# Twelve of the sixteen contraction tiles of two output-projection units run between the pieces of the last head, with the product's scale taken from a bound

## The chip, the cores and the metric

The kernel runs on the eight cores of one Trainium2 chip. Every core runs the same program: it owns 64 of the 512 prompt tokens and one of the eight sample sequences, and recomputes the window and the history that its tokens need, so no core waits for another. The metric is the device time in microseconds of the slowest core.

## The reference

One step of a two-layer decoder. Layer 0 is gated linear attention with four heads (key width 256, value width 512 each), layer 1 a windowed softmax attention. What matters here is the end of layer 0: each head's output `o` is normalised, multiplied by its gate, and the product of all heads goes through one output projection.

```python
o, S = gla_recurrence(q, k, v, g, s0, chunk)
o = rmsnorm(o, onorm).reshape(B, L, GLA_VAL_DIM) * jax.nn.silu(gate)
return x + o @ w_out, S
```

`S` is returned for the prompt and for the sample, so both states of each head are outputs.

## The kernel before

Every engine runs a program of its own, written out by hand; the order of the lines is the order of the work, and semaphores tie the five together.

**Units.** The weights come as 60 units of 256 columns (2 MB each), 24 of them for the four heads (q, k, gate, v), units 24 to 31 for the output projection (`outa`), 32 to 35 for the shared keys and values, then layer 1. A unit is cut into jobs of 128 columns (or halves of those); a job is 48 matmuls: 16 contraction tiles, each as high x high, high x low and low x high in fp16. Splitting a unit's weights into a high and a low fp16 half needs its scale, and the scale needs the sum of the unit's squares. So a unit's path is: load (SP, line 434) in two halves of 1 MB; squares (ScalarE, `stat`, line 897); their sum (TensorE, `total`, line 492); scale (VectorE, lines 1257 to 1260); the high halves (line 1309 on VectorE for the first, line 909 on ScalarE for the second); the low halves (VectorE, line 1313). TensorE issues `total(u + 1)` ahead of the first job of unit u, so unit u does not start before the next unit is loaded and squared.

**SP** holds the loads in one list, in order, each waiting for its slot. Behind the load of unit 27 it stores head 3's two states (`states_out`, lines 439 and 441), which waits for VectorE to have written them, and the loads of unit 28 and all later units stand behind these stores.

**A head's end.** After its projections, a head goes through: the last two transposes of v (line 482), the history state (line 674, fp32), the outputs (lines 688 to 694, fp32, four columns of 128 values, two to a PSUM bank), the norm (line 701), the window state (lines 707 and 708), and the sample state (line 713). ScalarE copies the results (lines 1090, 1098, 1107), squares the outputs (1110) and makes the norm's factor (1116, 1118); VectorE multiplies by factor and gate (`output_gate`, lines 1446 and 1451) and updates the states (1458, 1463). For heads 0 to 2 these pieces lie between the jobs of the next head. For head 3 they follow each other with nothing between.

**The product.** The gated outputs `O` of all heads are themselves scaled and split into fp16 halves. Their scale comes from the sum of their squares (line 1152 on ScalarE, 744 on TensorE), so it waits for head 3's output gate. Then ScalarE makes the high part in four quarters of four tiles (line 1164), VectorE the low part (line 1501), and unit 24 starts quarter by quarter. The update of the residual with a finished job is line 1374; GpSimd makes the factor that it needs (`product_factor`, lines 1657 and 1659) and later the squares of the new residual (1685, 1688).

Of the kernel before, what the change touches and what calls it, by code (L numbers as in the profile page):

```python
# [138 lines left out]

HI_EXP = 0x7F800000  # L140
# [57 lines left out]
def build(nc, I, O_):  # L198
# [6 lines left out]
    with ctx:  # L205
# [17 lines left out]
        VC = sb("VC", [P, NVEC + 2 * KV + 1])  # L223
# [7 lines left out]
        OSUM = sb("OSUM", [P, 4])  # L231
        OG_SUMS = ((0, 2, 0), (2, 3, 1), (3, HEADS, 3))
# [84 lines left out]

        def vec(name, n, p0=0, p1=P):
            return VC[p0:p1, VEC[name] + n:VEC[name] + n + 1]

# [53 lines left out]
        x1_in, sq1_step, sq1_total, rs1_step = sem("x1_in"), sem("sq1_step"), sem("sq1_total"), sem("rs1_step")  # L374
        xo_ready, rs_own_ready = sem("xo_ready"), sem("rs_own_ready")
# [15 lines left out]
        def all_low(engine):  # L391

            engine.wait_ge(h_ready, NK - len(LOW_BY_DVE))
            engine.wait_ge(h_ready_dve, len(LOW_BY_DVE))

# [84 lines left out]
        def _(pe):  # L480
# [33 lines left out]
            def job(j):  # L514
# [3 lines left out]
                if j >= BANKS:  # L518
                    pe.wait_ge(*freed(j - BANKS))
# [5 lines left out]
                for k in range(NK):  # L525
                    if j == FIRST[u] and k in (0, NK // 2):
                        pe.wait_ge(w_ready, 2 * u + (2 if k else 1))
                    if j == FIRST[U_OUTA] and k % 4 == 0:
                        pe.wait_ge(oa_ready, k // 4 + 1)
# [6 lines left out]
                last.then_inc(proj_done, 1)  # L536

# [139 lines left out]
            def outputs(h):  # L677
# [5 lines left out]
                for pair in range(2):  # L683
                    for v in (2 * pair, 2 * pair + 1):
# [11 lines left out]
                    last.then_inc(o_done, 1)  # L696
# [40 lines left out]
            for s in range(6):  # L737
                finish(HEADS - 1, s)


            pe.wait_ge(og_sum, len(OG_SUMS))
            pe.wait_ge(att_kept, NLEV * HEADS)
            for n, (_, _, c) in enumerate(OG_SUMS):
                last = mm(XP[1][:, 0:1], ones[:], OSUM[:, c:c + 1], start=(n == 0), stop=(n == len(OG_SUMS) - 1))
            last.then_inc(og_total, 1)
            for u in range(U_OUTA, U_KV):
                for j in unit_jobs(u):
                    job(j)
                    if j == FIRST[U_OUTA] + 1:
                        sample_state(HEADS - 1)  # L750
                    elif j == LAST[U_OUTA + 1]:
# [132 lines left out]
        def _(act):  # L884
# [117 lines left out]
            def unit_part(j):  # L1002
# [9 lines left out]
                if j == FIRST[u] and u + 1 < NU and u != U_KV:  # L1012
                    high(u + 1)
                if u == U_KV - 1:
# [104 lines left out]

            def finish(h, s):  # L1120
# [26 lines left out]
            def gated_squares(n):  # L1147
                a, b, c = OG_SUMS[n]
                act.wait_ge(og_ready, b)
                act.wait_ge(*((og_sum, n) if n else (w_stat, 2 * TURN[U_B + U_OUTA - 1] + 2)))  # L1150
                x = O[:, VT * a:VT * b, :].rearrange("p k t -> p (k t)")
                A(junk[:, 0:VT * (b - a) * LIVE], x, ACT.Square, accum_out=OSUM[:, c:c + 1]).then_inc(og_sum, 1)


            for s in range(5):
                finish(HEADS - 1, s)
                if s in (1, 2):
                    gated_squares(s - 1)
            gated_squares(2)
            act.wait_ge(proj_done, FIRST[U_OUTA])  # L1160
            act.wait_ge(og_scaled, 1)
            for c in range(4):
# [91 lines left out]
        def _(dve):  # L1254
# [16 lines left out]
            TS(VC[:, NVEC:], VC[:, VEC["sink"]:NVEC], -1.0, None, ALU.mult)  # L1271
# [29 lines left out]
            def split(u, pieces=(0, 1)):  # L1301

                if u >= 2:
                    dve.wait_ge(proj_done, LAST[u - 2] + 1)
# [474 lines left out]
```

## Time and profile before

| what | value |
|---|---|
| time, median of 3 runs | 903.76 us (900.06 to 912.5) |
| the profiled execution's own time | 891.75 us |
| its span (slowest core, core 7) | 889.8 us |
| spans of the eight cores | 871.2 to 889.8 us |
| TensorE busy | 804.3 us (90%) |
| ScalarE, VectorE, GpSimd busy | 592.9, 538.8, 175.5 us |
| chain that ended last | PE 58%, DVE 17%, issue 8%, DMA 8%, ACT 8% |

The page's times count from the first instruction. In timelines, a row gives the start, the busy time, the engine, the line, the instruction with its output and inputs, and in brackets how long the engine had stood before it and what released it. An fp32 matmul shows as two records. PE is TensorE, DVE VectorE, ACT ScalarE, POOL GpSimd. The granted clock is a share of 2.4 GHz: 0.50 is 1.2 GHz.

### The profile page before, as it was taken

How to read it: one execution, taken by the hardware profiler on the slowest of the kernel's cores; microseconds unless marked ns; L12 is line 12 of the kernel's file. 1: busy time of each engine (PE TensorE's matmuls, PEld its weight loads, DVE VectorE, ACT ScalarE, POOL GpSimd, SP SyncE). 2: the span in 40 equal slices, each digit the busy share in tenths (PEclk: the TensorE clock that was granted, in tenths of full speed). 3: DMA queues.
4: the chain of work that ended last, by engine and by line, in shares of the span. 5: the costliest groups of instructions: out<-in, count | busy, mean ns of one | idle time of the engine just before them, and what ended most of it. 6: DMA issues, size and time to landing. Idle time of an engine off the chain costs nothing.

```text
span 889.8 us, 19108 instructions; the slowest of 8 cores (871.2 to 889.8 us)
## 1 busy us (share of the span) xinstructions
PE 804.3 (90%) x8129; PEld 661.3 (74%) x8129; DVE 538.8 (61%) x758; ACT 592.9 (67%) x907; POOL 175.5 (20%) x130
## 2 busy tenths in 40 slices
PE   3789899999989999999999999998998898988786
PEld 1347788977778877787977688665997897767675
DVE  4894746422838332856321858006998969999487
ACT  4667787736575846585845586714579669889395
POOL 0680311210203010211110111001798110000000
PEclk9999999997999999999996999966999899989689
DMA  9905768473377582488371378721897678999750
GB/s 273 339 23 189 261 230 267 160 236 80 120 264 265 196 285 75 159 286 266 144 278 61 121 259 299 248 105 46 258 355 240 248 260 280 338 335 335 277 191 27
DMA packets 29812, 193.11 MB, mean 217 GB/s; under 512 B 3308, under 2 KB 5484, under 8 KB 7680
## 3 DMA queue, kind: packets, MB, share of 16 engines
q1 hardware_dynamic: 29312, 190.19, 62.3%
q0 software_dynamic: 416, 1.70, 0.7%
q8 instruction: 64, 1.05, 0.5%
q14 instruction: 20, 0.16, 0.1%
HBM read 186.46 MB, written 5.93 MB: 216 GB/s over the span
## 4 chain that ended last, share of the span: by engine, by line
PE 58%; DVE 17%; issue 8%; DMA 8%; ACT 8%; SPq 1%; POOL 0%; DVEq 0%; ACTq 0%
PE PB L533 11%; PE PB L534 11%; PE PB L535 11%; DVE w_lo_t L1313 8%; DMA raw<-in_w 7%; ACT w_hi_t L909 2%; PE YP L674 2%; PE XP L644 2%; DVE AR L1335 2%; PE YP L692 2%; DMA AR<-in_xT 2%; ACT junk L897 2%; DVE w_hi_t L1309 1%; PE T L482 1%; PE PB L509 1%
## 5 line engine op out<-in xcount | busy, mean ns | idle before, releaser
L533 PE MATMUL PB<-H,w_hi_t 128*128 128x266 f16 (+1 forms) x1376 | 367.1, 267 | 6.1 <-ACT AR L957 2.9
L534 PE MATMUL PB<-H,w_hi_t 128*128 128x266 f16 (+1 forms) x1376 | 368.7, 268 | 0.0
L535 PE MATMUL PB<-H,w_lo_t 128*128 128x266 f16 (+1 forms) x1376 | 365.4, 266 | 0.0
L897 ACT ACTIVATE junk<-raw 128x2048 bf16<-128x2048 f32 x114 | 217.5, 1908 | 73.3 <-DMA raw<-in_w 70.3
L1313 DVE SCALAR_TENSOR_TENSOR w_lo_t<-raw,SCL,w_hi_t 128x2048 f16<-128x2048 f32 x66 | 155.2, 2389 | 6.1 <-ACT w_hi_t L909 5.0
L533 PEld LDWEIGHTS PB<-H,w_hi_t 128*128 128x128 f16 x1376 | 134.3, 98 | 27.5 <-issue 8.6
L535 PEld LDWEIGHTS PB<-H,w_lo_t 128*128 128x128 f16 x1376 | 136.1, 99 | 14.4
L534 PEld LDWEIGHTS PB<-H,w_hi_t 128*128 128x128 f16 x1376 | 134.6, 98 | 14.4
L1657 POOL TENSOR_SCALAR SCL<-SCL,XS 128x1 f32<-128x1 f32 x28 | 36.6, 1307 | 449.4 <-DVE SCL L1260 449.4
L509 PE MATMUL PB<-AR,w_hi_t 128*128 128x68 f16 x768 | 85.2, 202 | 12.3 <-DVE w_lo_t L1313 9.9
L909 ACT ACTIVATE w_hi_t<-raw,SCL 128x2048 f16<-128x2048 f32 x34 | 68.0, 2000 | 40.6 <-DVE SCL L1260 40.3
L509 PEld LDWEIGHTS PB<-AR,w_hi_t 128*128 128x128 f16 x768 | 77.0, 102 | 17.9 <-issue 9.5
L511 PE MATMUL PB<-AR,w_lo_t 128*128 128x68 f16 x768 | 84.8, 201 | 2.3 <-issue 2.3
L510 PE MATMUL PB<-AR,w_hi_t 128*128 128x68 f16 x768 | 85.0, 204 | 0.0
L1446 DVE TENSOR_TENSOR AR<-AR 128x784 f32<-128x784 f32 x4 | 3.9, 976 | 130.1 <-ACT AR L1118 130.1
L511 PEld LDWEIGHTS PB<-AR,w_lo_t 128*128 128x128 f16 x768 | 77.5, 104 | 2.3 <-issue 2.3
L510 PEld LDWEIGHTS PB<-AR,w_hi_t 128*128 128x128 f16 x768 | 77.4, 102 | 0.0
L1313 DVE SCALAR_TENSOR_TENSOR w_lo_t<-raw,EARLY_SCL,w_hi_t 128x2048 f16<-128x2048 f32 x30 | 69.7, 2348 | 5.8 <-ACT w_hi_t L909 5.6
L1659 POOL TENSOR_SCALAR SCL<-SCL 128x1 f32<-128x1 f32 x36 | 63.7, 1770 | 3.2
L909 ACT ACTIVATE w_hi_t<-raw,EARLY_SCL 128x2048 f16<-128x2048 f32 x30 | 58.7, 1994 | 2.4 <-issue 2.4
L1313 DVE SCALAR_TENSOR_TENSOR w_lo_t<-H,EARLY_SCL,w_hi_t 128x2048 f16<-128x2048 f32 x18 | 41.8, 2347 | 3.3 <-ACT w_hi_t L909 3.2
L1309 DVE TENSOR_SCALAR w_hi_t<-raw,SCL 128x2048 f16<-128x2048 f32 x32 | 42.7, 1335 | 1.6 <-DVE SCL L1260 0.5
(236 smaller groups left out, 1234.1 us busy)
## 6 DMA issues: line engine op xcount, KB each, us to landing
raw<-in_w SPq DMA_DIRECT2D x144, 1024.0 KB, 9.1
H<-in_w SPq DMA_DIRECT2D x24, 1024.0 KB, 9.3
AR<-in_xT SPq DMA_DIRECT2D x4, 1064.0 KB, 11.7
AR<-in_s SPq DMA_DIRECT2D x4, 512.0 KB, 6.4
out_state_prompt<-AR SPq DMA_DIRECT2D x4, 512.0 KB, 10.7
out_state_sample<-AR SPq DMA_DIRECT2D x4, 512.0 KB, 10.9
AR<-in_xT SPq DMA_DIRECT2D x1, 1568.0 KB, 7.9
CST<-in_consts SPq DMA_DIRECT2D x1, 940.0 KB, 22.5
```

The source lines that it names most:

```text
L509: mm(bank, w_high, high, start=(k == 0 and c == 0), stop=False, skip_group_check=True)
L510: mm(bank, w_high, low, start=False, stop=False, skip_group_check=True)
L511: last = mm(bank, w_low, high, start=False, stop=(k == NK - 1), skip_group_check=True)
L533: mm(bank, w_high, high, start=(k == 0), stop=False)
L534: mm(bank, w_high, low, start=False, stop=False)
L535: last = mm(bank, w_low, high, start=False, stop=(k == NK - 1))
L897: A(junk[:], x, ACT.Square, accum_out=sums).then_inc(w_stat, 1)
L909: A(w_hi_t[:, u % 2, ks, :], RAWS[SLOT[place]][:, ks, :], ACT.Copy, scale=scl(u, 0)).then_inc(w_hi, 1)
L1309: TS(w_hi_t[:, u % 2, ks, :], source[:, ks, :], scl(u, 0), None, ALU.mult).then_inc(w_hi_dve, 1)
L1313: STT(out=w_lo_t[:, u % 2, ks, :], in0=source[:, ks, :], scalar=scl(u, 0), in1=w_hi_t[:, u % 2, ks, :], op0=ALU.mult, op1=ALU.subtract).th ...
L1657: G.tensor_scalar(scl(u, 3), scl(u, 2), of, factor, ALU.mult, ALU.mult).then_inc(us_step, 1)
L1659: G.tensor_scalar(scl(u, 4), scl(u, 3), -1.0, None, ALU.mult).then_inc(us_ready, 1)
```

## The change

The product's scale no longer waits for head 3's outputs. For heads 0 to 2 the sums of squares are as before, but taken inside the loop of head 3. For head 3 the squares are taken of the gate alone, times the output norm's weight and a constant `BOUND` of 22.7, a bound on the normalised output. So the scale is known before the last v job. With it, the first three quarters of the product (heads 0 to 2) are split while head 3 still runs. Units 24 and 25 are now run as eight quarters (`outa_part`), each of four contraction tiles and both column blocks, 24 matmuls; unit 25 accumulates in the bank `XP[0]`, so that both units are open at once. Five of the quarters lie between the pieces of head 3's end, the sixth behind its window state; the two that need head 3's own quarter of the product come last. The sample state moves from behind unit 24 to behind the first job of unit 26.

```diff
+BOUND = 22.7
...
+            head = HEADS - 1
+            rows(head, NF - 2)
+            rows(head, NF - 1)
+            outa_part(U_OUTA, 0)
+            history_state(head)
+            outa_part(U_OUTA, 1)
+            outputs(head, ((0,),))
+            outa_part(U_OUTA, 2)
+            outputs(head, ((1,),))
+            outa_part(U_OUTA + 1, 0)
+            outputs(head, ((2, 3),))
+            outa_part(U_OUTA + 1, 1)
+            output_norm(head)
+            window_state(head)
+            pe.wait_ge(og_scale_step, 1)
+            total(U_OUTA + 2)
+            outa_part(U_OUTA + 1, 2)
+            outa_part(U_OUTA, 3)
+            outa_part(U_OUTA + 1, 3)
+            for u in range(U_OUTA + 2, U_KV):
                 for j in unit_jobs(u):
                     job(j)
-                    if j == FIRST[U_OUTA] + 1:
+                    if j == FIRST[U_OUTA + 2]:
                         sample_state(HEADS - 1)
...
+            def outa_part(u, quarter):
...
+                if quarter % 2 == 0:
+                    pe.wait_ge(w_ready, 2 * u + (2 if quarter else 1))
+                pe.wait_ge(oa_ready, quarter + 1)
+                for k in range(4 * quarter, 4 * quarter + 4):
...
+            def product_total():
+
+                pe.wait_ge(og_sum, len(OG_COLUMNS))
+                pe.wait_ge(w_step, 3 * (U_OUTA + 1) + 1)
+                for n, c in enumerate(OG_COLUMNS):
+                    last = mm(SP_[:, 1:2], ones[:], OSUM[:, c:c + 1], start=(n == 0), stop=(n == len(OG_COLUMNS) - 1))
+                last.then_inc(og_total, 1)
...
+                        if h == HEADS - 1 and s == HEAD_JOBS - 2:
+                            total(U_OUTA + 1)
+                            product_total()
...
+                    if h == HEADS - 1 and s in (12, 13):
+                        gated_squares(s - 12)
+                    if h == HEADS - 1 and s == 15:
+                        gate_bounds()
...
+            head = HEADS - 1
+            rows_keep(head, NF - 2)
+            product_high(0)
+            rows_keep(head, NF - 1)
+            product_high(1)
+            product_high(2)
+            high(U_OUTA + 1)
+            state_keep(head)
+            stat(U_OUTA + 2)
+            output_square(head)
+            output_factor(head)
+            act.wait_ge(og_ready, HEADS)
+            product_high(3)
...
+            scale(U_OUTA + 1)
+            dve.wait_ge(og_total, 1)
+            scale_of(SP_[:, 1:2], OG[:, 0:1], OG[:, 1:2], OG[:, 2:3], og_scale_step, 0)
+            V.tensor_copy(OG[:, 6:7], OG[:, 1:2]).then_inc(og_scaled, 1)
+            finish(HEADS - 1, 0)
+            for c in range(3):
+                product_low(c)
+            split(U_OUTA + 1)
+            scale(U_OUTA + 2)
+            split(U_OUTA + 2, (0,))
+            output_gate(HEADS - 1)
+            product_low(3)
+            window_state(HEADS - 1)
...
-                elif j == FIRST[U_OUTA] + 1:
+                if j == LAST[U_OUTA + 1]:
                     sample_state(HEADS - 1)
```

SP's program is the same before and after. Three places show how the order moves; in all of them a row is an instruction with its output and inputs, its shape, and what it waits for.

VectorE at head 3's end, before: from the last scores taken over to the splits of unit 25 (`OG` holds the product's scale, `SCL` a unit's, `w_hi_t` and `w_lo_t` the weights' halves, `AR` the head's tiles).

```order
L1430 COPY_PREDICATED AR<-CST,XP 4x4
L1446 TENSOR_TENSOR AR<-AR 128x784 [waits o_sq,on_step]
L1451 SCALAR_TENSOR_TENSOR O<-AR,VC,O 128x196 [waits bank_free0,og_step]
...
L1257 TENSOR_SCALAR OG<-XP 128x1 [waits og_total]
...
L1496 COPY OG<-OG 128x1 [waits og_scale_step]
L1501 SCALAR_TENSOR_TENSOR H<-O,OG,H 128x4x196 [waits og_hi] x4
L1257 TENSOR_SCALAR SCL<-SP_ 128x1 [waits w_total,x1_in]
...
L1309 TENSOR_SCALAR w_hi_t<-raw,SCL 128x2048 [waits proj_done,w_step]
L1313 SCALAR_TENSOR_TENSOR w_lo_t<-raw,SCL,w_hi_t 128x2048 [waits w_hi_dve]
```

And after the change: the product's three low quarters (line 1590) and unit 25's split (1401, 1405) come first, then the scale of unit 26 (1346) and its first half's split, and behind these the output gate (1540, 1545) and the last low quarter.

```order
L1520 COPY_PREDICATED AR<-CST,XP 128x128 [waits att_kept,scores_done]
...
L1590 SCALAR_TENSOR_TENSOR H<-O,OG,H 128x4x196 [waits og_hi] x3
L1401 TENSOR_SCALAR w_hi_t<-raw,SCL 128x2048 [waits proj_done]
L1405 SCALAR_TENSOR_TENSOR w_lo_t<-raw,SCL,w_hi_t 128x2048 [waits w_hi_dve]
...
L1346 TENSOR_SCALAR SCL<-SP_ 128x1 [waits w_total]
...
L1401 TENSOR_SCALAR w_hi_t<-raw,SCL 128x2048 [waits outa_half,w_step]
L1405 SCALAR_TENSOR_TENSOR w_lo_t<-raw,SCL,w_hi_t 128x2048 [waits w_hi_dve]
L1540 TENSOR_TENSOR AR<-AR 128x784 [waits o_sq,on_step]
L1545 SCALAR_TENSOR_TENSOR O<-AR,VC,O 128x196 [waits bank_free0,og_step]
...
L1590 SCALAR_TENSOR_TENSOR H<-O,OG,H 128x4x196 [waits og_hi]
```

The gate now stands behind unit 26's scale, which waits for a sum from TensorE.

TensorE from head 3's window state on, before (`YP` the head's banks, `PB` the projections', `SP_` the sums of weight squares, `w_total`).

```order
L708 MATMUL YP<-AR 128x512
L744 MATMUL XP<-OSUM,ones 128x1 [waits att_kept,og_sum]
...
L492 MATMUL SP_<-WSUM,ones 128x1 [waits w_step,w_stat]
...
L533 MATMUL PB<-H,w_hi_t 128x196 [waits oa_ready,w_ready,bank_free0]
...
L533 MATMUL PB<-H,w_hi_t 128x196 [waits bank_free1]
...
L713 MATMUL YP<-AR 128x512 [waits s_new]
...
L492 MATMUL SP_<-WSUM,ones 128x1 [waits w_step,w_stat]
...
L533 MATMUL PB<-H,w_hi_t 128x196 [waits w_ready,bank_free0]
```

After the change, from the window state's last matmul: unit 26's sum, the third quarter of unit 25 (`XP`), the last of units 24 and 25, unit 27's sum, unit 26's first job and the sample state (line 752).

```order
L747 MATMUL YP<-AR 128x512
L506 MATMUL SP_<-WSUM,ones 128x1 [waits w_step,w_stat,og_scale_step]
L506 MATMUL SP_<-WSUM,ones 128x1
L567 MATMUL XP<-H,w_hi_t 128x196 [waits oa_ready,w_ready]
...
L567 MATMUL PB<-H,w_hi_t 128x196 [waits oa_ready]
...
L567 MATMUL XP<-H,w_hi_t 128x196 [waits oa_ready]
...
L506 MATMUL SP_<-WSUM,ones 128x1 [waits w_step,w_stat]
...
L545 MATMUL PB<-H,w_hi_t 128x196 [waits w_ready,bank_free0]
...
L752 MATMUL YP<-AR 128x512 [waits s_new]
```

The sample state went from behind unit 24's two jobs (first row of line 713) to behind the first job of unit 26.

ScalarE from the norm's factor on, before (line 1164 the product's high quarters, 909 the second high half of a unit, 897 the squares of a unit).

```order
L1118 ACTIVATE AR<-AR 128x196 [waits on_step]
L1152 ACTIVATE junk,OSUM<-O 128x784 [waits og_sum,og_ready]
L1164 ACTIVATE H<-O,OG 128x4x196 [waits og_scaled,proj_done]
...
L909 ACTIVATE w_hi_t<-raw,SCL 128x2048 [waits proj_done,w_step]
L897 ACTIVATE junk,WSUM<-raw 128x2048 [waits w_stat,w_in4,w_total]
L897 ACTIVATE junk,WSUM<-raw 128x2048 [waits w_stat,w_in5]
L909 ACTIVATE w_hi_t<-raw,SCL 128x2048 [waits proj_done,w_step]
```

After the change: the last high quarter, the high half of unit 26, the squares of unit 27 (`H`), the high half of unit 27 and the squares of unit 28.

```order
L1180 ACTIVATE AR<-AR 128x196 [waits on_step]
L1239 ACTIVATE H<-O,OG 128x4x196 [waits og_ready]
L969 ACTIVATE w_hi_t<-raw,SCL 128x2048 [waits proj_done,w_step]
L957 ACTIVATE junk,WSUM<-H 128x2048 [waits w_stat,w_in6,w_total]
L957 ACTIVATE junk,WSUM<-H 128x2048 [waits w_stat,w_in7]
L969 ACTIVATE w_hi_t<-H,SCL 128x2048 [waits proj_done,w_step]
L957 ACTIVATE junk,WSUM<-raw 128x2048 [waits w_stat,w_in0,w_total]
L957 ACTIVATE junk,WSUM<-raw 128x2048 [waits w_stat,w_in1]
```

The squares of unit 27 stand behind unit 26's high half, which waits for unit 24 to be done (`proj_done`).

## Rows read from the trace of the kernel before

**Rows 1.** Timeline of PE: start us, us, line, instruction, xcount [idle before]
```profile
574.08 0.33 PE L482 MATMUL T<-CST,AR 128*128 128x128 f32 x1 [0.84 <-ACT AR L1090]
...
574.76 5.43 PE L674 MATMUL YP<-AR 128*128 128x512 f32 x12 [0.35 <-ACT AR L1090]
...
587.66 0.85 PE L688 MATMUL YP<-AR 128*128 128x4 f32 x4
...
592.06 0.85 PE L688 MATMUL YP<-AR 128*128 128x4 f32 x4
...
642.26 0.24 PE L533 MATMUL PB<-H,w_hi_t 128*128 128x196 f16 x1
```

**Rows 2.** Windows: us; PE, PEld, DVE, ACT, POOL busy (count); clock, DMA, GB/s
```profile
584.00:597.00 13.00, 12.67 (x39) 9.64 (x39) 0.00 (x0) 0.78 (x2) 0.00 (x0) 0.50 0.01 2
613.00:617.50 4.50, 4.46 (x28) 4.17 (x29) 4.39 (x8) 2.76 (x3) 0.00 (x0) 0.50 0.00 0
617.50:623.50 6.00, 6.00 (x70) 5.80 (x68) 6.00 (x5) 4.48 (x5) 0.00 (x0) 0.99 0.00 0
642.00:684.00 42.00, 41.61 (x497) 41.26 (x494) 38.71 (x48) 32.74 (x28) 37.72 (x31) 1.00 0.86 312
688.00:690.00 2.00, 0.00 (x0) 0.00 (x0) 2.00 (x4) 1.93 (x2) 0.00 (x0) 0.84 0.96 295
```

**Rows 3.** Waits of SP, 560 to 700: us, times, longest
```profile
SPq L439 <- DVE AR L1458: 47.9, 1, 47.9
```

**Rows 4.** Timeline of SP: store of the sample state, a load behind it
```profile
626.52 0.34 SPq L441 DMA_DIRECT2D out_state_sample<-AR  x1
...
627.98 0.46 SPq L434 DMA_DIRECT2D raw<-in_w  x1
```

**Rows 5.** Timeline of DVE, 601 to 630
```profile
601.96 0.98 DVE L1446 TENSOR_TENSOR AR<-AR 128x784 f32<-128x784 f32 x1 [29.35 <-ACT AR L1118]
...
602.97 1.42 DVE L1451 SCALAR_TENSOR_TENSOR O<-AR,VC,O 128x196 f32<-128x196 f32 x4
...
611.86 3.87 DVE L1501 SCALAR_TENSOR_TENSOR H<-O,OG,H 128x784 f16<-128x784 f32 x4 [1.07 <-ACT H L1164]
...
624.88 1.61 DVE L1463 SCALAR_TENSOR_TENSOR AR<-AR,YP 128x512 f32<-128x512 f32 x2 [0.87 <-PE YP L713]
...
626.41 0.15 DVE L1257 TENSOR_SCALAR SCL<-SP_ 128x1 int32<-128x1 int32 x1
...
626.84 1.29 DVE L1309 TENSOR_SCALAR w_hi_t<-raw,SCL 128x2048 f16<-128x2048 f32 x1
...
628.16 2.48 DVE L1313 SCALAR_TENSOR_TENSOR w_lo_t<-raw,SCL,w_hi_t 128x2048 f16<-128x2048 f32 x1
```

**Rows 6.** DMA issues, 628.1 to 628.2: xcount, KB, us to landing
```profile
raw<-in_w SPq DMA_DIRECT2D x1, 1024.0 KB, 10.1
```

**Rows 7.** Timeline of ACT, 545 to 641
```profile
555.12 1.91 ACT L897 ACTIVATE junk<-raw 128x2048 bf16<-128x2048 f32 x1 [7.33 <-DMA raw<-in_w]
...
616.09 2.00 ACT L909 ACTIVATE w_hi_t<-raw,SCL 128x2048 f16<-128x2048 f32 x1 [1.74 <-DVE SCL L1260]
...
638.79 1.91 ACT L897 ACTIVATE junk<-raw 128x2048 bf16<-128x2048 f32 x1
...
640.61 0.19 ACT L897 ACTIVATION_READ_ACCUMULATOR junk<-raw 128x1 f32 x1
```

**Rows 8.** Timeline of PE: first half of the sum at 842
```profile
842.21 0.38 PE L866 MATMUL XP<-OSUM,ones 128*128 128x1 f32 x2 [2.64 <-ACT junk L1241]
```

**Rows 9.** Timeline of PE: head 0's outputs, norm, window state
```profile
195.53 0.51 PE L688 MATMUL YP<-AR 128*128 128x4 f32 x4
...
197.97 0.51 PE L688 MATMUL YP<-AR 128*128 128x4 f32 x4
...
214.32 1.49 PE L701 MATMUL T<-AR,ones 128*128 128x196 f32 x8
...
221.19 1.12 PE L707 MATMUL YP<-AR 64*128 64x512 f32 x2
```

More of the change, by code:

```diff
@@ L536, in job @@
                 last.then_inc(proj_done, 1)
+            def outa_part(u, quarter):
+                if quarter == 0:
+                    if u == U_OUTA:
+                        for c in range(CT):
+                            pe.wait_ge(*freed(FIRST[u] + c - BANKS))
+                    else:
+                        pe.wait_ge(att_kept, NLEV * HEADS)
+                if quarter % 2 == 0:
+                    pe.wait_ge(w_ready, 2 * u + (2 if quarter else 1))
+                pe.wait_ge(oa_ready, quarter + 1)
+                for k in range(4 * quarter, 4 * quarter + 4):
+                    high, low = operands(u, k, 0, LIVE)
+                    for c in range(CT):
+                        bank, first = bank_of(FIRST[u] + c), k == 0 and (u == U_OUTA or c == 0)
+                        w_high = w_hi_t[:, u % 2, k, c * P:(c + 1) * P]
+                        w_low = w_lo_t[:, u % 2, k, c * P:(c + 1) * P]
+                        mm(bank, w_high, high, start=first, stop=False, skip_group_check=True)
+                        mm(bank, w_high, low, start=False, stop=False, skip_group_check=True)
+                        last = mm(bank, w_low, high, start=False, stop=(k == NK - 1), skip_group_check=True)
+                        if k == NK - 1:
+                            last.then_inc(proj_done, 1)
+                if (u, quarter) == (U_OUTA, 1):
+                    last.then_inc(outa_half, 1)
             def first_keys():
@@ L682, in outputs @@
                 pe.wait_ge(s0_in, 16 * (h + 1))
-                for pair in range(2):
-                    for v in (2 * pair, 2 * pair + 1):
+                for vs in pairs:
+                    for v in vs:
+                        pair = v // 2
                         base, cols = (v % 2) * LIVE, slice(v * P, (v + 1) * P)
@@ L1011, in unit_part @@
                     return
-                if j == FIRST[u] and u + 1 < NU and u != U_KV:
+                if j == FIRST[u] and u + 1 < NU and u not in (U_OUTA, U_KV):
                     high(u + 1)
+                if u == U_OUTA:
+                    return
                 if u == U_KV - 1:
@@ L1301, in split @@
             def split(u, pieces=(0, 1)):
-                if u >= 2:
+                if u == U_OUTA + 2 and pieces == (0,):
+                    dve.wait_ge(outa_half, 1)
+                elif u >= 2:
                     dve.wait_ge(proj_done, LAST[u - 2] + 1)
@@ L1356, in unit_part @@
                 kind, n = UNITS[u]
-                if j == FIRST[u] and u < U_B and u != U_KV:
+                if j == FIRST[U_OUTA + 1]:
+                    split(U_OUTA + 2, (1,))
+                elif j == FIRST[u] and u < U_B and u not in (U_OUTA, U_KV):
                     next_unit(j)
@@ L1670, in _ @@
                 product_factor(u)
+            for u in range(U_OUTA, U_OUTA + 3):
+                product_factor(u)
             pool.wait_ge(og_ready, HEADS)
```

91 lines of the change are left out of this document (45 added, 46 removed).

## The prediction

> **What bounds the kernel now.** I read TensorE's timeline first, where the change sits [rows 1]. The last transposes of head 3 start at 574.08 us, the history state at 574.76, and unit 27 of the projections at 642.26. These 68.2 us are what the change rearranges. The rows at 587.66 and 592.06 start two successive output columns: 4.40 us each. The next view is the busy time and granted clock by stretch [rows 2]. From 584 to 597 the clock is 0.50, the level of 1.2 GHz. It is 0.50 still when the output projection has begun (28 matmuls in 4.5 us, 0.161 us each), and 0.99 from 617.5 on (70 in 6.0 us, 0.0857 each). From 642 to 684 TensorE is busy 41.6 of 42.0 us: there the projection units follow each other at TensorE's pace, and what reaches unit 27 late is late by as much behind it.
>
> The third view is the waits of SP, the queue that loads the weights [rows 3]. It stood 47.9 us behind the store of head 3's prompt state. In SP's order the loads of unit 28 come after the stores of both states. The timeline shows it [rows 4]: the store of the sample state goes out at 626.52, when VectorE has written that state (its update starts at 624.88 and takes 1.61, to 626.49 [rows 5]), and the second half of unit 28's weights is issued at 627.98. By the list of issues it lands 10.1 us later, at 638.1 [rows 6]: 11.6 us behind the sample state. ScalarE squares that half by 640.8 [rows 7], and TensorE, which needs the sum of these squares ahead of unit 27, starts it at 642.26. So there was 1.5 us to spare. The whole weight stream of the rest hangs on the sample state of head 3.
>
> **The change, part by part.** *The product's sum.* Six matmuls of one column and unit 25's sum now stand ahead of the last v job. One such matmul in two records takes 0.38 us at most [rows 8], so six cost 1.4 to 2.3, and VectorE has to answer between the two sums (0.15 of its 0.43 us scale [rows 5]). I take 2.0, on the path. ScalarE's moved squares of three heads (2352 columns) cost 2.2 us at 1.91 for 2048 and lie where it waited 7.33 us for weights; the four squares of the bound (784 columns, 0.7, and four reads of 0.19) come after that wait, 1.5 us, and all that follows them on TensorE is later by 2.0 anyway [rows 7]. I cost them at nothing; without that cover they add 1.5.
>
> *Quarters between the pieces.* The copies that the last transposes wait for end at 574.0 [rows 1], now 576.0. ScalarE's high quarter is 1.07 with its links and VectorE's low one 1.0 (3.87 for four [rows 5]), so TensorE starts the first quarter at 578.1. Up to the end of the window state it now runs five quarters of 24 matmuls, 2.06 each at 0.0857; the history state, 5.43 [rows 1]; four output columns; the norm; the window state. The full-rate price of these is in head 0 [rows 9]: a column 2.44 (195.53 to 197.97), the norm 1.49, a window piece 1.12, four of them some 4.3. That is 10.3 + 5.4 + 9.8 + 1.5 + 4.3 = 31.3, to 609.4. It holds if the clock stays at 1.0. In head 0 the columns ran at the full rate behind projection jobs, and here a quarter stands ahead of the first, the second and the third of them; I take it.
>
> *The last quarter.* VectorE's order is now scale of unit 26, its first half's split, and only then the output gate. The sum that the scale waits for is put behind the window state on TensorE. So from 609.4: sum 0.2, scale and link 0.5, high half 1.3, low half 2.5, gate 0.98 + 1.42, high quarter 1.07, low quarter 1.0 [rows 5], links 0.1: 9.1. TensorE has one quarter to fill this and stands 6.8 us. Unit 24's last quarter starts at 618.5. In the stretch 688 to 690 the engine did nothing and the mean clock fell to 0.84 [rows 2], so I take this quarter at the half rate, 3.86, to 622.4; at the full rate it would end 1.8 earlier.
>
> The Trainium skill, "TensorE: Matmul & The Clock Gate", section "HAM oscillation — how this bites in real kernels", says that short groups of matmuls between waits start each at the half clock, so that filling a gap with small groups pays less than their full-rate price. By it unit 26, which starts after another wait, would lose 2.25 more, and the sum below would be 10.3 instead of 8.0.
>
> *Unit 26.* ScalarE may split unit 26's second half only when unit 24 is done, and the squares of unit 27 stand behind that: 2.0 + 2 x 2.1 less overlaps [rows 7], 6.1 with the link, none of it under matmuls but unit 25's last quarter. Unit 26 starts at 628.6. The head's end has then gained; but the gain ends here.
>
> *The sample state.* It was made after unit 24 and is now made after the first job of unit 26: 48 matmuls, 4.1, then 2.0 (two pieces of 512 columns [rows 9]) and 0.8 to VectorE's end. It is written at 635.5, against 626.49: 9.0 later. VectorE's split of unit 27 is queued behind it, and the bank that unit 27 reuses behind that; they would be ready at about 642.8.
>
> *Unit 27.* From there SP needs 11.6 to have unit 28's weights in, ScalarE 2.0 for the squares, TensorE 0.2: 649.3. That is 7.0 behind 642.26, after some 8 us of idle TensorE. A start at the half rate costs half of the 4.5 us that unit 24 spent there [rows 2], 2.25. Against it the prompt state's store has left earlier and does not share the engines with the load (0.5 MB at 312 GB/s [rows 2] is 1.7; I take 1.3). **Sum: +7.0 + 2.25 - 1.3 = +8.0 us.** SP's own list is not changed. GpSimd's squares of units 24 and 25 start later with the sample state; TensorE's stand gives them the time. Everything behind unit 27 moves along, since TensorE sets its pace there [rows 2].
>
> Bounds of the sum: with no half-rate start, 2.25 and 1.8 less, and with a load that lands 2 us sooner still, +2; with a half-rate start of unit 26 as well, +10.3, and with the store's saving gone, +11.6.
>
> **The rivals.** *Half clock through the pieces, slower by more than 2%.* In the rows the fall came in the outputs. If the clock falls there again and the quarters do not lift it, the five quarters cost 9.0 more, the columns 4 x 1.96 = 7.8, norm and window up to 5.8: 22 in all. The point from which it decides is the first column after the second quarter. Against it: head 0's columns at 2.44. Time: 903.76 + 8 + 22 = 934. Chance 0.10.
>
> *The weights are not what unit 27 waits for, no slower than before.* If unit 28 has landed and been squared by the time the bank is free, unit 27 starts by VectorE: sample state at 633.7 (no half-rate quarter), scale 0.5, split 1.3 + 5.0, add 0.4, so 641.0, or 1.3 us ahead of before: 902.5. It decides if landing and squares take under 7 us after the state instead of 13.6. For it: the engines carry less at that time than before. Against it: 2.5 MB at 312 GB/s are 8 us alone. With the scatter of the runs, chance 0.18.
>
> *The quarters do not overlap*, because TensorE waits for each low quarter: VectorE has nothing else to do then (it sat idle 29.35 us ahead of the gate [rows 5]), so I give this no chance of its own.
>
> **The numbers.** The sum stands against the profiled execution, 891.75 us; that is 12.0 below the median of the three timed runs, 903.76 (900.06 to 912.5). I add it to the median: 911.8. Forecast 0.72. The runs of one kernel spread by some 5 us to either side, so the range goes from 896 (the second rival and that spread) to 924 (the upper bound of the sum and that spread, 903.76 + 11.6 + 8.7). The first rival is left out above. Two per cent, 18 us, is about what a measurement of this kernel can tell from no change: faster by that needs a gain that no case holds, 0.02; slower is the first rival and a tail of the forecast, 0.11; the rest, 0.87, lies between.
>
> **What would show it.** In the profile after: unit 26's first matmul 4 to 8 us earlier, relative to the head's last transposes, than before; a stand of TensorE of 6 to 8 us ahead of the last quarter, released by VectorE's low quarter; the store of the sample state some 9 us later; a second stand of 6 to 10 us ahead of unit 27, released by ScalarE's squares of unit 28, which wait for the load. The clock of the pieces at 1.0 and 0.50 after each stand. It is wrong if unit 27 starts without a wait, if the clock is 0.50 in the outputs, or if unit 28's weights are loaded ahead of the sample state.

## The result

The kernel after takes 913.13 us in the median of 20 runs (904.68 to 943.13), the kernel before 904.3 us (20 runs, 896.18 to 987.55): a ratio of 1.0117, 95% interval 1.009 to 1.0144. By this ratio it is slower by 10.6 us, by the medians by 8.8. Beside the last experiments it was timed once more: 907.12 against 894.69 us, 1.0136 (1.0108 to 1.0165), which is 12.2 us by the ratio and 12.4 by the medians. So the change costs time, clear of the noise and less than 2%; 8.0 us were forecast, 911.8 us in all. In the first eight experiments the runs of one kernel, of before too, lay 14 to 97 us apart on disturbed chips, so that their times settle nothing of this size; the traces do.

The profiled execution of after took 913.92 us, 912.0 us of span on core 6. These rows of TensorE's timeline answer to [rows 1]: start us, us, line, instruction, count, and in brackets the idle time before and its releaser.

```profile
574.57 1.47 PE L766 MATMUL SP_<-OSUM,ones 128*128 128x1 f32 x12 [0.35 <-DVE SCL L1346]
...
584.61 0.33 PE L496 MATMUL T<-CST,AR 128*128 128x128 f32 x1 [0.84 <-ACT AR L1152]
...
586.62 0.32 PE L567 MATMUL PB<-H,w_hi_t 128*128 128x196 f16 x1 [1.68 <-DVE H L1590]
...
590.49 1.96 PE L711 MATMUL YP<-AR 128*128 128x512 f32 x2
...
620.13 0.19 PE L506 MATMUL SP_<-WSUM,ones 128*128 128x1 bf16 x2
...
628.94 0.35 PE L567 MATMUL PB<-H,w_hi_t 128*128 128x196 f16 x1 [6.56 <-DVE H L1590]
...
639.18 0.20 PE L506 MATMUL SP_<-WSUM,ones 128*128 128x1 bf16 x2 [3.92 <-ACT junk L957]
...
645.09 1.98 PE L752 MATMUL YP<-AR 4*128 4x512 f32 x4
...
660.97 0.21 PE L506 MATMUL SP_<-WSUM,ones 128*128 128x1 bf16 x2 [9.55 <-ACT junk L957]
661.07 0.32 PE L545 MATMUL PB<-H,w_hi_t 128*128 128x196 f16 x1
```

Unit 24's quarters stand in line 567. From the last transposes (584.61) to unit 27 (661.07) it is 76.5 us, before 68.2 [rows 1]; three stands of 6.56, 3.92 and 9.55 us lie in it. The product's sum ahead of the last v job added another 1.9. VectorE, ScalarE and SP show what the stands waited for:

```profile
620.37 0.16 DVE L1346 TENSOR_SCALAR SCL<-SP_ 128x1 int32<-128x1 int32 x1 [26.11 <-PE SP_ L506]
...
624.41 0.97 DVE L1540 TENSOR_TENSOR AR<-AR 128x784 f32<-128x784 f32 x1
...
646.25 1.61 DVE L1557 SCALAR_TENSOR_TENSOR AR<-AR,YP 128x512 f32<-128x512 f32 x2 [7.99 <-PE YP L752]
```
```profile
633.14 2.00 ACT L969 ACTIVATE w_hi_t<-raw,SCL 128x2048 f16<-128x2048 f32 x1 [5.33 <-PE PB L569]
635.05 1.89 ACT L957 ACTIVATE junk<-H 128x2048 bf16<-128x2048 f32 x1
...
658.91 1.91 ACT L957 ACTIVATE junk<-raw 128x2048 bf16<-128x2048 f32 x1 [1.46 <-DMA raw<-in_w]
```
```profile
647.88 0.34 SPq L455 DMA_DIRECT2D out_state_sample<-AR  x1
648.26 4.21 SPq L448 DMA_DIRECT2D raw<-in_w  x6
```

VectorE held the output gate (line 1540) behind unit 26's scale, for which it waited 26.11 us. ScalarE held unit 27's squares behind unit 26's high half. SP issued unit 28's load right behind the store of the sample state, which VectorE finished at 647.86. The windows (columns as in [rows 2]) show the clock: 0.50 at the first quarter, 0.50 to 0.57 behind the later stands, and 1.00 through the pieces from 594 to 622.

```profile
586.00:592.00 6.00, 5.38 (x26) 4.31 (x27) 5.96 (x6) 3.14 (x3) 0.00 (x0) 0.50 1.09 391
594.00:622.00 28.00, 28.00 (x199) 21.40 (x198) 1.82 (x5) 7.68 (x12) 1.12 (x1) 1.00 0.01 2
629.00:632.00 3.00, 3.00 (x19) 2.79 (x20) 1.20 (x2) 0.00 (x0) 1.06 (x3) 0.50 0.95 301
640.00:644.00 4.00, 4.00 (x31) 3.72 (x29) 0.00 (x0) 0.00 (x0) 0.00 (x0) 0.57 0.02 4
660.00:664.00 4.00, 3.03 (x21) 2.78 (x22) 2.67 (x5) 3.25 (x4) 2.18 (x2) 0.50 0.98 352
```

### The profile page after: what moved, and what is told of

It reads as the page before. It is cut to its first block, busy times and chain, and to the rows that moved or that the text cites. A ratio compares the mean times of both kernels' runs of the same rounds, so it can differ in the third digit from the quotient of the medians.

```text
span 912.0 us, 19134 instructions; the slowest of 8 cores (877.7 to 912.0 us)
## 1 busy us (share of the span) xinstructions
PE 805.7 (88%) x8135; PEld 664.2 (73%) x8135; DVE 537.5 (59%) x759; ACT 593.4 (65%) x913; POOL 176.1 (19%) x130
## 4 chain that ended last, share of the span: by engine, by line
PE 56%; DVE 15%; DMA 12%; issue 9%; ACT 7%; SPq 1%; POOL 0%; DVEq 0%; ACTq 0%
PE PB L545 11%; PE PB L546 11%; PE PB L547 10%; DMA raw<-in_w 10%; DVE w_lo_t L1405 7%; PE YP L711 2%; ACT w_hi_t L969 2%; DVE AR L1427 2%; PE XP L681 2%; DMA AR<-in_xT 2%; PE YP L730 2%; ACT junk L957 2%; PE T L496 1%; PE PB L523 1%; PE XP L655 1%
## 5 line engine op out<-in xcount | busy, mean ns | idle before, releaser
L545 PE MATMUL PB<-H,w_hi_t 128*128 128x266 f16 (+1 forms) x1312 | 354.3, 270 | 4.0 <-ACT AR L1017 3.9
L546 PE MATMUL PB<-H,w_hi_t 128*128 128x266 f16 (+1 forms) x1312 | 355.9, 271 | 0.0
L547 PE MATMUL PB<-H,w_lo_t 128*128 128x266 f16 (+1 forms) x1312 | 353.1, 269 | 0.0
L545 PEld LDWEIGHTS PB<-H,w_hi_t 128*128 128x128 f16 x1312 | 129.7, 99 | 26.8 <-issue 6.5
L547 PEld LDWEIGHTS PB<-H,w_lo_t 128*128 128x128 f16 x1312 | 131.0, 100 | 14.6
L546 PEld LDWEIGHTS PB<-H,w_hi_t 128*128 128x128 f16 x1312 | 129.8, 99 | 14.6
L1758 POOL TENSOR_SCALAR SCL<-SCL,XS 128x1 f32<-128x1 f32 x28 | 38.8, 1387 | 454.5 <-DVE SCL L1349 454.5
L523 PE MATMUL PB<-AR,w_hi_t 128*128 128x68 f16 x768 | 83.9, 200 | 12.7 <-DVE w_lo_t L1405 10.2
L524 PE MATMUL PB<-AR,w_hi_t 128*128 128x68 f16 x768 | 83.8, 202 | 0.0
L1760 POOL TENSOR_SCALAR SCL<-SCL 128x1 f32<-128x1 f32 x36 | 71.8, 1996 | 3.1
## 6 DMA issues: line engine op xcount, KB each, us to landing
AR<-in_xT SPq DMA_DIRECT2D x4, 1064.0 KB, 12.2
out_state_sample<-AR SPq DMA_DIRECT2D x4, 512.0 KB, 10.4
```

The costliest lines, as they stand in the source:

```text
L523: mm(bank, w_high, high, start=(k == 0 and c == 0), stop=False, skip_group_check=True)
L524: mm(bank, w_high, low, start=False, stop=False, skip_group_check=True)
L545: mm(bank, w_high, high, start=(k == 0), stop=False)
L546: mm(bank, w_high, low, start=False, stop=False)
L547: last = mm(bank, w_low, high, start=False, stop=(k == NK - 1))
L1758: G.tensor_scalar(scl(u, 3), scl(u, 2), of, factor, ALU.mult, ALU.mult).then_inc(us_step, 1)
```

## The experiments

The runs are compared by a stretch that the trace of every core has: from the start of TensorE's sum of weight squares ahead of unit 23 ("sum 24") to that ahead of unit 31 ("sum 32"), with the sums between as marks. In the kernel before, sum 26 stands ahead of unit 25; in all others behind the window state. Means in us over the cores on which units 29 to 31 ran at the full clock (their number in the second column):

| kernel | cores | 24 to 26 | 26 to 27 | 27 to 28 | 28 to 29 | 29 to 32 | stretch |
|---|---|---|---|---|---|---|---|
| before | 8 | 79.9 | 9.0 | 8.2 | 8.3 | 25.1 | 130.4 |
| after, first trace | 2 | 65.9 | 18.8 | 20.8 | 10.6 | 24.6 | 140.7 |
| after, again | 8 | 66.6 | 18.9 | 21.1 | 10.2 | 24.6 | 141.3 |
| loads first | 6 | 67.1 | 19.1 | 15.1 | 11.6 | 24.6 | 137.4 |
| before, loads first | 8 | 79.9 | 8.8 | 8.2 | 8.4 | 25.1 | 130.3 |
| sample state early | 8 | 65.9 | 18.9 | 13.0 | 9.0 | 24.6 | 131.4 |
| gate first | 4 | 66.4 | 10.4 | 21.6 | 10.0 | 24.6 | 132.9 |
| squares early | 8 | 66.8 | 14.7 | 19.8 | 10.4 | 24.6 | 136.2 |
| stands filled | 6 | 66.9 | 17.4 | 20.2 | 8.2 | 24.7 | 137.3 |
| first stands filled | 8 | 65.7 | 18.7 | 20.7 | 10.6 | 24.6 | 140.3 |
| all four | 8 | 66.7 | 8.2 | 9.9 | 10.1 | 24.8 | 119.7 |
| all four, first stands filled (second trace) | 8 | 64.7 | 8.2 | 9.9 | 10.3 | 24.7 | 117.7 |
| the same, unit 27 too | 8 | 65.3 | 8.2 | 8.4 | 8.7 | 27.3 | 117.8 |

The stretch of after is 10.9 us longer than that of before, and the time of after was 10.6 and 12.2 us longer by the ratios: the stretch holds the loss. By sum 26 the kernel before has run the four quarters of unit 24 and the sample state, and after five quarters of both units; it is there 13 us sooner. Most of that is the clock of the pieces. From the first output matmul to the end of the window state TensorE took 24.3 to 28.5 us on the eight cores of before (core 7: 580.86 to 609.08), only 1.4 of it idle. In after the same pieces took 15.4 us on all 16 traced cores: 23.5 from the second quarter to sum 26, less four quarters of 2.04. On core 7 of before the norm took 2.98 us and a matmul pair of the window state 2.07, about twice the full-rate prices in [rows 9]:

```profile
598.09 2.98 PE L701 MATMUL T<-AR,ones 128*128 128x196 f32 x8 [1.42 <-ACT AR L1110]
...
607.01 2.07 PE L708 MATMUL YP<-AR 128*128 128x512 f32 x2
```

That it is the quarters between the pieces that keep the clock up fits these cores; no run tests it by itself. The loss comes behind sum 26.

The medians of the eight experiments with scattered times were, beside 919.73 us for before: loads first 912.96, sample state early 923.33, gate first 931.21, squares early 922.8. Beside 911.76 for before they were: before with loads first 911.68, stands filled 954.93, all four 908.18, all four with the first stands filled 900.93. So the single changes are shown in the stretch alone; times that can be compared exist only for after, for first stands filled and for the last two kernels of the table.

**The theory** was that of the prediction: instructions queued behind something that they need not wait for (the gate, unit 27's squares, the sample state, unit 28's load). **The rival**: each wait, once taken away, is replaced by the next; and a second one: half-rate starts are the larger part.

**Loads first.**

```diff
-                elif u == U_OUTA + RAW:
+                elif u == U_OUTA + RAW + 3:
                     states_out(HEADS - 1)
```

> Only SP's list is changed against the kernel after: the loads of units 28 to 30 now stand ahead of the two stores of head 3's states, not behind them. Theory (the store of the sample state is what unit 27 waits for): unit 28 is loaded and squared long before it is needed; the 9.55 us stand of TensorE ahead of unit 27 shrinks to what VectorE leaves, which in the trace after gives the bank back at 655.28 against 661.07, so 5.5 to 6 us less: ratio to the kernel before 1.005, and the stand about 3.5 us, released by VectorE. Rival (the loads are late because the engines or the slot are, not because of SP's order): stand 9.5 us again, ratio 1.012.

Measured: 27 to 28 fell from 21.1 to 15.1, by the 6 us that were expected. But unit 27 itself took 1.3 longer, and the stretch fell by only 3.9. The stand (core 1, TensorE) is 2.82 and 0.54 us, close to the 3.5 expected: first for ScalarE's squares, which stand behind unit 27's high half and so wait for VectorE's scale and no longer for a load, then for the bank.

```profile
638.39 0.21 PE L506 MATMUL SP_<-WSUM,ones 128*128 128x1 bf16 x2 [2.82 <-ACT junk L957]
639.15 0.34 PE L545 MATMUL PB<-H,w_hi_t 128*128 128x196 f16 x1 [0.54 <-DVE AR L1468]
```

**The same change in the kernel before.** The diff is the same.

> The kernel before with SP's list changed as in the run with the loads ahead of the stores. In the trace of before 1.5 us lay between the end of unit 28's squares and unit 27. Theory (the store's place in SP's list cost nothing while the sample state was made early): the same stretch, 130.4 us, within 0.6, ratio 1.000. Rival (the store delayed the loads of before too): the stretch falls by as much as in the kernel after, some 4 us, ratio 0.996.

Measured: 130.3 against 130.4, as the theory said. SP's order cost nothing until the sample state moved.

**Sample state early.**

```diff
             outa_part(U_OUTA + 1, 3)
+            sample_state(head)
...
-                    if j == FIRST[U_OUTA + 2]:
-                        sample_state(HEADS - 1)
-                    elif j == LAST[U_OUTA + 2]:
+                    if j == LAST[U_OUTA + 2]:
```

> Against the kernel after, only the sample state's two pieces on TensorE move: from behind the first job of unit 26 to right behind unit 25's last quarter, into the 3.9 us in which TensorE stood there for the squares of unit 27. Theory (the later sample state delays the store, the store the weights): the state is written some 8 us sooner (640 instead of 647.9 on the time line of the kernel after), its store leaves 8 us sooner, unit 27 starts about 8 us sooner, bounded below by the end of unit 26; ratio 1.003. Rival (unit 27 waits for the weights whatever the store does): the stand ahead of unit 27 stays at 9.5 us or grows by the 2 us that the pieces no longer fill there; ratio 1.012.

Measured: 27 to 28 is 13.0 instead of 21.1 and unit 27's own time 1.2 shorter; the stretch 9.9 less. On core 0, VectorE and SP:

```profile
618.81 1.40 DVE L1556 SCALAR_TENSOR_TENSOR AR<-AR,YP 128x512 f32<-128x512 f32 x2
```
```profile
620.24 0.34 SPq L455 DMA_DIRECT2D out_state_sample<-AR  x1
620.62 4.59 SPq L448 DMA_DIRECT2D raw<-in_w  x6
```

The loads still go out 0.4 us behind the store; the gain is that the state is ready sooner, 0.4 us behind sum 27 here and 8.7 us behind it in after (639.18 to 647.86 in the rows of the result). Moving the sample state alone recovers 9.9 of the 10.9 us.

**Gate first.**

```diff
-            scale(U_OUTA + 2)
-            split(U_OUTA + 2, (0,))
             output_gate(HEADS - 1)
             product_low(3)
+            scale(U_OUTA + 2)
+            split(U_OUTA + 2, (0,))
             window_state(HEADS - 1)
```

> Against the kernel after, only VectorE's order changes: the output gate and the last low quarter of the product stand ahead of unit 26's scale and its first half's split. Theory (the gate was queued behind a wait for TensorE's sum): the gate starts by 617.5 instead of 624.4, the last high and low quarters are done by 621.5, and the 6.56 us stand ahead of unit 24's last quarter is gone, with the half-rate start behind it (1.8); unit 26 starts 8 us sooner and all behind it: ratio 1.003. Rival (the gain is eaten by the next wait, since unit 26 now waits for its split, or unit 27 for its weights): the first stand goes, but the stands ahead of unit 26 and 27 grow by as much; ratio 1.009 to 1.012.

Measured: 26 to 27 fell from 18.9 to 10.4, and 27 to 28 stayed: 8.4 us less. On core 1 the gate stands ahead of TensorE's sum 26 (598.97), not behind it:

```profile
595.81 0.98 DVE L1540 TENSOR_TENSOR AR<-AR 128x784 f32<-128x784 f32 x1 [19.95 <-ACT AR L1180]
...
600.32 0.16 DVE L1346 TENSOR_SCALAR SCL<-SP_ 128x1 int32<-128x1 int32 x1
```

**Squares early.**

```diff
             stat(U_OUTA + 2)
+            stat(U_OUTA + 3)
             output_square(head)
...
-                elif j < FIRST[u] + 2 and u + 2 < U_B and u != U_KV:
+                elif j < FIRST[u] + 2 and u + 2 < U_B and u not in (U_OUTA + 1, U_KV):
```

> Against the kernel after, only ScalarE's order changes: the squares of unit 27 stand behind those of unit 26, inside the head's end, where ScalarE waits for TensorE, and no longer behind unit 26's high half. Theory (unit 26 waited for these squares): the 3.92 us stand ahead of unit 26 goes, unit 26 starts right behind unit 25's last quarter and at the full rate, 4 to 5.7 us sooner, and the sample state and unit 27 with it; ratio 1.006. Rival (unit 26's first low half or its scale is as late): the stand shrinks by under 1.5 us; ratio 1.011.

Measured: 26 to 27 is 14.7, 4.2 less, and the stretch 5.1 less. Sum 27 (core 0, 620.26) follows the quarters without a stand, and what is left is 0.47 us in the middle of unit 26's first job, for VectorE's low half:

```profile
620.26 0.19 PE L506 MATMUL SP_<-WSUM,ones 128*128 128x1 bf16 x2
...
622.98 0.26 PE L545 MATMUL PB<-H,w_hi_t 128*128 128x196 f16 x1 [0.47 <-DVE w_lo_t L1406]
```

**Stands filled.** Matmuls of two constants, 192 columns, whose result nothing reads:

```diff
+            def warm(n):
+                for _ in range(n):
+                    mm(XP[1][:, 0:WIN], top_half(ident), top_half(C("window")), start=True, stop=True)
...
             rows(head, NF - 1)
+            pe.wait_ge(att_kept, NLEV * HEADS)
+            warm(18)
...
+            warm(80)
             outa_part(U_OUTA, 3)
...
+                if u < U_OUTA + 4:
+                    warm(50 if u == U_OUTA + 2 else 110)
```

> The kernel after with extra matmuls on TensorE that nothing reads (two constants, 192 columns, into an XP bank that is free there), in the stands ahead of the first quarter (18), of unit 24's last quarter (80) and of units 26, 27 (50, 110) and further units up to 27. Stretch read on every core: from the weight sum ahead of unit 23 to the one ahead of unit 31; before 130.4 us, after 140.3 and 141.1 on the two cores that ran the units at the full clock. Theory (the part of the loss that the sum did not hold is half-rate starts: 2.4 us at the first quarter, 1.8 at the last, 1.7 at unit 26, 1.8 at unit 27): the clock is 1.0 behind each filled stand and the stretch about 7.5 us shorter, 133.5; what is left to before, 3 us, is the waits. Rival (the slow starts come from something else, as late operands): the same durations behind the stands, stretch 140 to 143.

Measured: 137.3 on six cores, 4.0 less, where 7.5 were expected. The clock is 1.00 behind the stands (core 0), unit 26's first job takes 4.2 us there (617.37 to 621.58) instead of the 5.8 in the rows of the result, unit 27 takes 8.2 us instead of 10.2, and 26 to 27 is 1.5 shorter. But the time up to sum 26 did not fall, and the 110 matmuls last about 1 us longer than the wait that they fill. As far as this run shows, the half-rate starts are not the larger part of the loss. Two cores, 2 and 3, took 158 and 154 us for the stretch; core 3 ran 80 us of it at 0.81 without a pause of TensorE (the second fence).

```profile
600.00:620.00 20.00, 20.00 (x238) 19.99 (x237) 12.44 (x18) 6.85 (x6) 6.50 (x7) 1.00 0.24 79
640.00:660.00 20.00, 20.00 (x240) 19.93 (x238) 19.53 (x27) 15.03 (x13) 15.05 (x12) 1.00 1.01 336
```
```profile
600.00:680.00 80.00, 80.00 (x674) 71.67 (x673) 29.21 (x40) 25.89 (x27) 22.48 (x24) 0.81 0.34 130
```

**First stands filled.** Only the two stands ahead of the first quarter (0.84 and 1.68 us), with 8 and 18 such matmuls.

```diff
             rows(head, NF - 2)
+            pe.wait_ge(att_kept, NLEV * HEADS)
+            warm(8)
             rows(head, NF - 1)
+            warm(18)
             outa_part(U_OUTA, 0)
```

> The kernel after with only the 8 and 18 matmuls that nothing reads in the two stands ahead of the first quarter. Theory (the first quarter and the first part of the history state ran at half the clock because TensorE stood 0.84 and 1.68 us just before): the first quarter takes 2.1 to 2.2 us instead of 3.4 to 4.1 on every core, and the time from its start to the sum behind the window state falls by 1.7 to 2.5 us; ratio to the kernel after 0.998. Rival (it is the change of kind of matmul, or of operands): 3.4 to 4.1 us again.

Measured: the first quarter took 2.03 us on all eight cores, against 2.03 to 3.88 without (the distance of its start from the history state's, below 575.25 to 577.28 on core 3, above 586.62 to 590.49). So the slow start was the clock. But 24 to 26 fell by only 0.9, where 1.7 to 2.5 were expected, and the ratio is 1.0144 (1.011 to 1.0179) beside 1.0136 for after: no gain in the time. On two of the eight cores the clock fell later instead, in the fourth output column, and cost 3.2 us up to sum 26: the second fence is core 0.

```profile
573.41 1.72 PE L771 MATMUL XP<-CST 128*128 128x192 bf16 x18
...
575.25 0.24 PE L567 MATMUL PB<-H,w_hi_t 128*128 128x196 f16 x1
...
577.28 5.35 PE L711 MATMUL YP<-AR 128*128 128x512 f32 x12
```
```profile
602.00:606.00 4.00, 4.00 (x30) 3.48 (x28) 0.00 (x0) 0.00 (x0) 0.00 (x0) 1.00 0.02 4
606.00:610.00 4.00, 4.00 (x17) 2.97 (x17) 0.00 (x0) 1.08 (x3) 0.00 (x0) 0.50 0.00 0
```

**After again.** The kernel after, unchanged.

> The kernel after, unchanged, beside the others on the same chip: both theories expect a stretch of 140 to 141 us on cores that run the units at the full clock, and a ratio near 1.012. It tells whether units 28 to 31 at a clock under 1.0, as on six cores of the first trace of after, belong to the change (then again on most cores) or to that run (then on few or none).

Measured: units 29 to 31 at the full rate on all eight cores, and 1.0136. The slower units 28 to 31 of the first trace (9.70 us on some of six cores) do not come with the change.

**All four.** The four single changes together; VectorE's window state also goes ahead of unit 26's scale.

```diff
             output_gate(HEADS - 1)
             product_low(3)
             window_state(HEADS - 1)
+            scale(U_OUTA + 2)
+            split(U_OUTA + 2, (0,))
```

> The kernel after with all four single changes: loads ahead of the stores; the sample state on TensorE right behind unit 25's last quarter; the gate, the last low quarter and the window state on VectorE ahead of unit 26's scale and split; unit 27's squares in the head's end. Alone, they shortened the stretch of 141 us to 137.2, 131.9, 133.6 and 136.8. Theory (the four waits stand one behind the other, and with all gone the quarters between the pieces are a gain): sums at 20.7, 45.0, 8.3, 8.3 and 4 times 8.3, so 115 to 118 us, 13 us under before; ratio 0.986. Rival (behind them VectorE's splits bound unit 26 and 27, since all is now due at once): 123 to 126, ratio 0.994.

Measured: 119.7 us, between the two theories' figures; 21.6 less than after, where the single gains (3.9, 9.9, 8.4, 5.1) add up to 27.3. By the table some 4 us of the difference lie in 27 to 28, which the load and the sample state both shorten, and some 2 in 26 to 27, which the gate and the squares both shorten: these pairs remove in part the same wait. What is left stands ahead of unit 27, and on six of the eight cores unit 27 starts at the half rate (10.55 us for the unit, 8.91 on the other two).

**All four, first stands filled.** With the two filled stands of above.

> The run with all four changes, and 8 and 18 matmuls that nothing reads in the two stands of TensorE ahead of the first quarter. Theory (the first quarter and the history state began at half the clock after those stands): the second part of the stretch, from the sum ahead of unit 24 in the order after to the one ahead of unit 25's third quarter, falls from 45.0 by 2.4 to 42.6 us, and the whole with it; ratio 0.984. Rival (the clock falls whatever TensorE does there, or the extra matmuls push the first quarter back by what they give): 44.5 to 45.5.

Measured: 118.1, and 24 to 26 shorter by 1.6, where 2.4 were expected. The same kernel was then measured again:

> The kernel with all four changes and the two filled stands once more, for an interval: stretch 117 to 119 us, ratio to before 0.984 to 0.988, and 0.972 to 0.977 to the kernel after beside it, if the stretch is what moves the time; 0.995 to 1.005 if a lower clock in what follows takes it back.

Measured: stretch 117.7, time 885.4 us against 894.69, ratio 0.9861 (0.9823 to 0.9898). Against after beside it, 885.4 to 907.12, that is 0.976 by the medians: the time is 21.7 us shorter, the stretch 23.6. Against before the stretch is 12.7 us shorter, the time 9.3 by the medians and 12.4 by the ratio. On core 0 two stands are left at unit 27:

```profile
614.14 0.20 PE L506 MATMUL SP_<-WSUM,ones 128*128 128x1 bf16 x2 [1.38 <-ACT junk L963]
614.90 0.34 PE L545 MATMUL PB<-H,w_hi_t 128*128 128x196 f16 x1 [0.56 <-DVE AR L1475]
```

**The same, unit 27 too.**

```diff
+                if j == FIRST[U_OUTA + 2]:
+                    stat(U_OUTA + 4)
                 if j == FIRST[u] and u + 1 < NU and u not in (U_OUTA, U_KV):
                     high(u + 1)
...
+                elif j == FIRST[U_OUTA + 2]:
+                    scale(u + 1)
+                    split(u + 1, (0,))
...
+                    if j == FIRST[U_OUTA + 2]:
+                        split(u + 1, (1,))
```

> The run with all four changes and the two filled stands, and two more: ScalarE squares unit 28 ahead of unit 27's high half (it stood idle 5.7 us there), and VectorE takes unit 26's first bank out between the two low halves of unit 27, not behind both. In that run unit 27 started 1.9 us after unit 26's last matmul, first by the squares, then by the bank, and ran 10.55 us instead of 8.19 on most cores. Theory (two queues, each with the needed instruction behind work that could wait): no stand ahead of unit 27 and no slow start, stretch 117.9 less 1.7 less 2.2, so 114; ratio to before 0.983 to 0.986. Rival (unit 27 then waits in its middle for its second half, which is late by as much): stretch 117 to 118.

Measured: not the theory's 114, but the rival's figure, by another way. Unit 27 starts without a stand and at the full rate (3.1 us less from sum 27 to 29), but units 28 and 29 now wait, 2.6 us: stretch 117.8, ratio 0.9855 (0.9824 to 0.9886), no gain. From 600 to 640 (core 5) VectorE is busy 39.37 of 40 us, the third figure behind the window's length. TensorE's stands at units 28 and 29 end with VectorE's bank (0.75 and 0.35 us) and ScalarE's squares (0.36 and 1.12), and ScalarE itself stood up to 4.4 us for VectorE's scale. So VectorE is most likely the bound here, and moving its work about would give little more; no run takes work from it.

```profile
600.00:640.00 40.00, 37.42 (x423) 35.36 (x421) 39.37 (x49) 25.60 (x21) 37.08 (x33) 1.00 0.83 261
```

## Why the prediction came out as it did

The forecast of a small loss held, and its three waits were there; its sum was too small by 2.6 and 4.2 us against the two ratios, and two of its terms are why. That the median of 913.13 lies only 1.3 us from the forecast time is in part luck. Of the signs that it named, unit 26's first matmul came 5.3 us earlier behind the head's last transposes than before (54.7 against 60.0; 4 to 8 were named), and the store of the sample state 12.7 us later, the product's sum counted in (some 9 were named). On the profiled cores, step by step:

- **Product's sum**: 2.0 forecast, 1.9 measured. **Start of the first quarter**: 2.02 behind the last transposes forecast, 2.01 measured.
- **The five quarters and the pieces**: this step failed in its size. 31.3 us were forecast at the full rate; from 586.62 to 620.13 it was 33.5. The columns, norm and window state ran at the full rate, as taken from head 0, on all 16 traced cores of after (23.5 us from the second quarter to sum 26 on each). But the first quarter and the start of the history state ran at 0.50 in the row above, after stands of 0.84 and 1.68 us. Over the eight cores of the second trace the step took 30.8 to 33.6 us; on four of them the last v job ahead of it took 7.2 to 7.3 us instead of 5.6 as well, behind the six one-column sums. The prediction named both small stands' causes and priced them, and did not ask what clock stands behind them.
- **The last quarter**: a stand of 6.8 forecast, 6.56 measured; half rate behind it, as forecast.
- **Unit 26**: started 10.3 us behind that quarter's start, 10.1 forecast. **Its first job**: 4.1 forecast, 5.8 measured (639.28 to 645.09), with the clock at 0.57 from 640 to 644. This is the second term that was mis-sized; with the stand ahead of it filled the job took 4.2. The prediction had weighed it and left it out of the sum.
- **Sample state to unit 27**: 647.86 to 661.07, 13.2; 11.6 + 2.0 + 0.2 less 1.3 were forecast, 12.5. **Half-rate start of unit 27**: 2.25 forecast; 10.2 against 8.2 us for the unit, 2.0.

Together the misses are 2.2 at the first quarter, 1.7 at unit 26's first job and 0.7 at the load, less 0.3 and 0.25 elsewhere: 8.0 becomes about 12, and the two ratios gave 10.6 and 12.2.

The clock at unit 26 is where the Trainium skill had been set aside ("TensorE: Matmul & The Clock Gate", "HAM oscillation — how this bites in real kernels"). Its rule, that short groups between waits each start slow, made the sum 10.3; the row of 0.57 bears it out there. The run with the first stands filled qualifies it: with that stand gone the fall came later on two cores, in a place without a stand.

**The rivals.** Half clock through the pieces did not happen on any traced core of after. When the first stands were filled it did on two of eight, from the fourth column through the quarter behind it, at 3.2 us and not 22. That unit 27 does not wait for weights is refuted by two runs: with the loads ahead of the stores it starts 6 us sooner, with the sample state earlier 8. What then stands next is 3.4 us for ScalarE's squares and VectorE's bank, so the rival had the next bound right, not the present one.

Unforeseen was how cheap the repair is. The prediction saw that the gate, the squares and the load were each queued behind something and added up their prices; it took the change as one thing and did not say that without these places the quarters would be worth 11 us (130.4 to 119.7).

## What to carry to other kernels

When work is filled in between the pieces of a chain, look at what the filled-in order pushes back on every other engine's queue: here the fill was worth some 11 us once the queues were put right, most of it through the clock of the pieces, and four placements that left work behind a wait had cost 22. Read each stand's releaser, then ask what stands ahead of it in that engine's own order and whether it could wait. And price the first group of matmuls behind every stand at both clocks, the small stands too.

## What the runs showed of the hardware

- The same stand does not always bring the slow start. In the second trace of after TensorE stood 1.68 us ahead of the first quarter on core 6 too, and that quarter ran at the full rate, 2.03 us; on that core the v job before had run slow (7.27 us). On core 1 the quarter took 2.03 us as well, behind the same stand and a v job at the usual rate (5.6 us). Filling the stand removed the slow start on all eight cores, and on two the clock fell in the outputs. What decides between these places no run here settles.
- In the run with all stands filled, the granted clock of core 3 was 0.81 from 600 to 680 us, and that of core 2 was 0.80; cores 0 and 1 of the same die ran that stretch at 1.00 and 0.96. The Trainium skill ("TensorE: Matmul & The Clock Gate", "Part 1: The HAM clock gate (the "warmup" mystery)") tells of a share of 13/16 for the whole die when several of its cores run dense matmuls together. In the second trace of after all eight cores ran units 29 to 31 at 8.19 us each, at 1.00. So here the share is met in some runs and not in others, and on two cores of a die and not on all. How much of the 954.93 us of that kernel (before: 911.76) is the lower clock and how much the added matmuls no run separates.

```profile
660.00:680.00 20.00, 20.00 (x243) 20.00 (x241) 17.33 (x23) 15.31 (x13) 17.87 (x17) 1.00 0.87 280
```

The row is core 0 of that second trace.
